# The RWKV-7 chunk scan in 64x64 tiles, with the levels of one chunk pair among the state steps of the pair ahead

### What does this kernel compute?

```python
def frame_step(state, inp):
    r_t, w_t, k_t, v_t, kk_t, a_t = inp
    sa = jnp.einsum("bhvk,bhk->bhv", state, -kk_t)
    state = (state * w_t[:, :, None, :]
             + sa[..., None] * (kk_t * a_t)[:, :, None, :]
             + v_t[..., None] * k_t[:, :, None, :])
    return state, jnp.einsum("bhvk,bhk->bhv", state, r_t)
```

### Which lines change?

- Every block of the scan is stored as a 64x64 tile for each chunk and head: partition half = chunk parity xor head parity, chunk and head pair along the free axis (2 x 4 x 64 columns). The masked zero quarters are gone.
- Every product of the scan is a 64x64 by 64x64 matmul; the four PE transposes of a head pair become products with a 64x64 identity.
- The state is kept as 64x64 tiles, and its decay is a broadcast column in place of a mask block made by GpSimd.
- Level masks are made a level ahead into two buffers; most blocks have two buffers, by pair.
- The state steps of pair cp-1 stand among the levels of pair cp, and the norm and gate of pair cp-2 too. The last pair's steps stand among the first projections.
- The convolution on GpSimd is cut into 16 pieces spread over the levels; the residual input is loaded into another place.

The core of the diff (in the new loop, removed lines are left out):

```diff
+        def cell(n):
+            return ring[:, n * 512:(n + 1) * 512].rearrange("p (c j t) -> p c j t", c=2, j=NJ)
+
+        def cells(n):
+            return [cell(n), cell(n + 1)]
+        state = [ring[:, n * 256:(n + 1) * 256].rearrange("p (j v) -> p j v", j=NJ) for n in range(2)]
+        atm, btm, ktm, vtm, LL, UI, TI, LB, QB, QK = (cells(n) for n in range(1, 21, 2))
+        MT, XI, mv, u0, wt, sa = (cell(n) for n in range(21, 27))
+        tmp_state = ring[:, 27 * 512:27 * 512 + 256].rearrange("p (j v) -> p j v", j=NJ)
...
-                for name, left, right in (("L1", at, bt), ("LT", bt, at), ("MT", kt_, at), ("QB", bt, rt_),
-                                          ("QK", kt_, rt_)):
-                    for par in range(2):
-                        b = fill((name, cp, par))
-                        ch = slice(par * 64, par * 64 + 64)
-                        for j in range(NJ):
-                            last = mm(bank(b, j * P, (j + 1) * P), left[ch, j, cols], right[ch, j, cols],
-                                      start=True, stop=True)
-                        last.then_inc(full[b], 1)
...
+            def half_of(q):
+                return slice(q * C, q * C + C)
+
+            def cell_out(b, q, j):
+                return psum[half_of(q), b * 512 + j * C:b * 512 + (j + 1) * C]
+
+            def products(name, cp, left, right):
+
+                b = [fill((name, cp, c)) for c in range(2)]
+                for j in range(NJ):
+                    for c in range(2):
+                        cc = slice(cp * P + c * C, cp * P + (c + 1) * C)
+                        for par in range(2):
+                            last = mm(cell_out(b[c], c ^ par, j), left[half_of(par), j, cc], right(half_of(par), j, cc),
+                                      start=True, stop=True)
+                        if j == NJ - 1:
+                            last.then_inc(full[b[c]], 1)
+
+            def against(right):
+                return lambda rows, j, cc: right[rows, j, cc]
+
+            def time_major(name, cp, source):
+
+                products(name, cp, source, lambda rows, j, cc: cm[rows, C_ID, :])
+
+            def level_x(cp, lev):
+                pe.wait_ge(lb_ready, cp * NLEV + lev + 1)
+                for c in range(2):
+                    pe.wait_ge(u_ready[c], cp * (NLEV + 1) + lev + 1)
+                    b = fill((("X", lev), cp, c))
+                    for j in range(NJ):
+                        for q in range(2):
+                            last = mm(cell_out(b, q, j), LB[(cp * NLEV + lev) % 2][half_of(q), c, j, :],
+                                      UI[cp % 2][half_of(q), c, j, :], start=True, stop=True)
+                    last.then_inc(full[b], 1)
+
+            def level_u(cp, lev):
+                for c in range(2):
+                    pe.wait_ge(t_ready[c], cp * NLEV + lev + 1)
+                    pe.wait_ge(x_ready[c], cp * NLEV + lev + 1)
+                    b = fill((("U", lev), cp, c))
+                    for j in range(NJ):
+                        for q in range(2):
+                            last = mm(cell_out(b, q, j), TI[cp % 2][half_of(q), c, j, :], XI[half_of(q), c, j, :],
+                                      start=True, stop=True)
+                    last.then_inc(full[b], 1)
+
...
+            def chunk_in(c):
+
+                pe.wait_ge(wt_ready, c // 2 + 1)
+                if c > 0:
+                    pe.wait_ge(st_ready, c)
+                b = fill(("sa", c))
+                for j in range(NJ):
+                    for par in range(2):
+                        last = mm(cell_out(b, c % 2 ^ par, j), wt[half_of(par), c % 2, j, :], state[c % 2][half_of(par), j, :],
+                                  start=True, stop=True)
+                last.then_inc(full[b], 1)
+
+            def chunk_state(c):
+
+                cp = c // 2
+                pe.wait_ge(sa_ready, c + 1)
+                pe.wait_ge(tm_act, 2 * cp + 2)
+                pe.wait_ge(tm_dve, 2 * cp + 2)
+                b = fill(("st", c))
+                for j in range(NJ):
+                    for left, right, start in ((ktm[cp % 2], vtm[cp % 2], True), (btm[cp % 2], sa, False)):
+                        for par in range(2):
+                            q = half_of(c % 2 ^ par)
+                            last = mm(cell_out(b, par, j), left[q, c % 2, j, :], right[q, c % 2, j, :], start=start,
+                                      stop=not start, skip_group_check=True)
+                last.then_inc(full[b], 1)
+
...
+            products("LT", 0, bt, against(at))
+            products("L1", 0, at, against(bt))
...
+            for cp in range(NCP):
+                gn, c0, c1 = cp - 2, 2 * cp - 2, 2 * cp - 1
+                level_x(cp, 0)
                 if cp > 0:
+                    chunk_in(c0)
+                time_major("tm_v", cp, v_)
+                level_u(cp, 0)
+                if cp > 0:
+                    o_bank = fill(("o", c0))
+                    out_of_keys(c0, o_bank, True)
+                    out_of_state(c0, o_bank, False)
+                products("MT", cp, kt_, against(at))
+                level_x(cp, 1)
+                if cp > 0:
+                    chunk_state(c0)
+                if gn >= 0:
+                    scan_squares_sum(gn)
+                level_u(cp, 1)
+                if cp > 0:
+                    out_of_sa(c0, o_bank)
+                key_value(cp)
+                level_x(cp, 2)
+                if cp > 0:
+                    chunk_in(c1)
+                time_major("tm_a", cp, at)
+                if cp == last_cp:
+                    pe.wait_ge(conv_rec, 1)
+                    for j in (0, 1):
                         b = fill(("conv_spread", j))
                         mm(bank(b), mats[:, M_SPREAD + j, :], conv_rms, start=True, stop=True).then_inc(full[b], 1)
+                level_u(cp, 2)
+                if cp > 0:
+                    o_bank = fill(("o", c1))
+                    out_of_state(c1, o_bank, True)
+                products("QK", cp, kt_, against(rt_))
+                level_x(cp, 3)
+                if cp > 0:
+                    chunk_state(c1)
+                if gn >= 0:
+                    scan_spread(gn)
+                    gate_product(gn)
+                level_u(cp, 3)
+                if cp > 0:
+                    out_of_keys(c1, o_bank, False)
+                    out_of_sa(c1, o_bank)
+                if cp < last_cp:
+                    products("LT", cp + 1, bt, against(at))
+                else:
+                    for j in (2, 3):
+                        b = fill(("conv_spread", j))
+                        mm(bank(b), mats[:, M_SPREAD + j, :], conv_rms, start=True, stop=True).then_inc(full[b], 1)
+                level_x(cp, 4)
+                if cp == CONV_SUM_AT:
+                    pe.wait_ge(conv_y, NJ)
+                    b = fill(("conv",))
+                    packed_sums(bank(b), lambda j: pT[:, Q_C + j, :]).then_inc(full[b], 1)
+                if cp < last_cp:
+                    products("L1", cp + 1, at, against(bt))
+                level_u(cp, 4)
+                products("QB", cp, bt, against(rt_))
+                time_major("tm_k", cp, kt_)
+                time_major("tm_b", cp, bt)
+                solved_keys(cp)
+                if cp > 0:
+                    pe.wait_ge(o_ready, 2 * cp)
+                    scan_mean(cp - 1)
 
...
+            pe.wait_ge(y_ready, 2)
+            project(0, 0)
+            chunk_state(NCH - 2)
+            gate_product(last_cp - 1)
+            out_of_sa(NCH - 2, o_bank)
+            project(0, 1)
+            chunk_in(NCH - 1)
...
+                    if lev > 1:
+                        filled(pool, (("X", lev - 2), cp, 1))
+                    elif cp > 0:
+                        filled(pool, (("X", NLEV - 2 + lev), cp - 1, 1))
+                    m = cm[:, C_LEV + lev:C_LEV + lev + 1, :].to_broadcast((P, 2 * NJ, C))
+                    pool.tensor_tensor(LB[(cp * NLEV + lev) % 2].rearrange("p c j t -> p (c j) t"),
+                                       LL[cp % 2].rearrange("p c j t -> p (c j) t"), m, ALU.mult).then_inc(lb_ready, 1)
+                    step = cp * NLEV + lev
+                    for n in range(step * 8 // 7, min((step + 1) * 8 // 7, 4 * NJ)):
+                        conv_piece(n)
```

More of the change, by code:

```diff
@@ L250, in build @@
                 plan(("p", q), q % 4)
+        last_cp = NCP - 1
+        plan2("LT", 0, 6)
+        plan2("L1", 0, 4)
         for cp in range(NCP):
-            for n in range(4):
-                plan(("tm", cp, n), n)
-            for name, b in (("L1", 4), ("LT", 6), ("MT", 0), ("QB", 2), ("QK", 4)):
-                for par in range(2):
-                    plan((name, cp, par), b + par)
-            if cp > 0:
[L258 to L284, removed]
@@ new lines, in build @@
+            plan2("tm_b", cp, 6)
+            plan2("wt", cp, 4)
+            plan(("u0", cp), 6)
```

(191 more changed lines are left out.)

477 lines of the change are left out of this document (219 added, 258 removed).

### Where does the old version spend its time?

One profiled execution on the slowest core, in us unless ns is written; L12 is line 12 of the kernel. 1 busy time (PEld: TensorE's weight loads), 2 busy tenths in 40 slices (PEclk: granted clock), 3 DMA queues, 4 the chain that ended last, 5 costly groups with the idle time before them and its releaser, 6 DMA issues.

```text
span 1611.3 us, 22954 instructions
## 1 busy us (share of the span) xinstructions
PE 1462.8 (91%) x8032; PEld 615.0 (38%) x8033; DVE 520.5 (32%) x1105; ACT 199.1 (12%) x326; POOL 304.3 (19%) x213
## 2 busy tenths in 40 slices
PE   6999988989996699999999978899988898999993
PEld 3444468888744223323323322223322232323320
DVE  1114564575443522223222221213311331223221
ACT  2004221222210000001000100000000000001012
POOL 0000037642450111211111112111211121111111
PEclk9999998999998799999999999999999999999996
DMA  8112000001245689999999999999999999999964
GB/s 346 67 64 79 0 1 1 1 1 52 74 183 198 238 336 405 405 411 407 408 412 406 397 412 404 409 406 411 409 400 410 412 409 402 408 409 405 408 220 128
DMA packets 93434, 457.40 MB, mean 284 GB/s; under 512 B 13662, under 2 KB 13662, under 8 KB 58864
## 3 DMA queue, kind: packets, MB, share of 16 engines
q1 hardware_dynamic: 82768, 437.85, 67.1%
q0 software_dynamic: 10624, 18.96, 5.1%
HBM read 443.98 MB, written 17.37 MB: 286 GB/s over the span
## 4 chain that ended last, share of the span: by engine, by line
PE 60%; SPq 13%; DMA 12%; issue 6%; DVE 4%; PEld 1%; POOL 1%; DVEq 1%; PEldq 1%; ACT 1%; POOLq 0%; ACTq 0%
PE psum L1535 16%; DMA weight_ring<-in_w_gu 10%; PE psum L1583 9%; SPq L382 8%; PE psum L1321 7%; PE psum L1542 6%; SPq L377 4%; PE psum L1591 4%; PE psum L1446 3%; PE psum L1357 2%; PE psum L1365 2%; PEld psum L1321 1%; DMA work_area<-h_scratch,rows_to_gather 1%; DVE weight_ring L750 1%; DVE work_area L750 1%
## 5 line engine op out<-in xcount | busy, mean ns | idle before, releaser
L1535 PE MATMUL psum<-weight_ring,work_area 128*64 128x512 f32 x2048 | 473.8, 605 | 47.3 <-DMA weight_ring<-in_w_gu 44.9
L1535 PEld LDWEIGHTS psum<-weight_ring,work_area 128*64 128x64 f32 x2048 | 137.8, 138 | 354.4 <-issue 255.9
L500 POOL DMA_INDIRECT sum_scratch<-work_area,rows_to_add x64 | 97.5, 1524 | 855.1 <-DVE work_area L758 439.5
L1583 PE MATMUL psum<-weight_ring,work_area 128*64 128x512 f32 x1024 | 243.4, 611 | 1.1 <-DMA weight_ring<-in_w_down 0.9
L754 DVE TENSOR_SCALAR work_area<-psum 128x512 f32<-128x512 f32 (+1 forms) x48 | 31.6, 685 | 529.8 <-PE psum L1558 281.5
L1321 PE MATMUL psum<-work_area,weight_ring 128*128 128x512 f32 x416 | 181.6, 595 | 5.2 <-issue 2.7
L1583 PEld LDWEIGHTS psum<-weight_ring,work_area 128*64 128x64 f32 x1024 | 67.0, 138 | 154.1 <-issue 140.8
L1542 PE MATMUL psum<-weight_ring,work_area 128*32 128x512 f32 x1024 | 123.1, 598 | 0.0
L1321 PEld LDWEIGHTS psum<-work_area,weight_ring 128*128 128x128 f32 x416 | 78.2, 190 | 107.9 <-issue 107.9
L676 ACT ACTIVATE work_area<-psum 128x512 f32<-128x512 f32 x32 | 19.1, 597 | 642.7 <-PE psum L1558 345.2
L496 POOL DMA_INDIRECT work_area<-h_scratch,rows_to_gather x62 | 63.9, 1031 | 36.7 <-issue 18.6
(11 more groups left out here) (213 smaller groups left out, 1270.0 us busy)
## 6 DMA issues: line engine op xcount, KB each, us to landing
weight_ring<-in_w_gu SPq DMA_DIRECT2D x256, 1024.0 KB, 20.4
weight_ring<-in_w_down SPq DMA_DIRECT2D x256, 512.0 KB, 22.9
weight_ring<-in_w_in SPq DMA_DIRECT2D x13, 1024.0 KB, 4.9
work_area<-in_x SPq DMA_DIRECT2D x8, 512.0 KB, 4.7
weight_ring<-in_w_out SPq DMA_DIRECT2D x1, 4096.0 KB, 26.1
sum_scratch<-work_area SPq DMA_DIRECT2D x5, 512.0 KB, 3.6
h_scratch<-work_area SPq DMA_DIRECT2D x4, 512.0 KB, 2.7
work_area<-sum_scratch SPq DMA_DIRECT2D x4, 512.0 KB, 5.3
```

The lines of the kernel that those rows point to most:

```text
L500: pool.indirect_dma_start(dst, bass.IndirectOffsetOnAxis(ap=rows, axis=0), y, None, compute_op=ALU.add).then_inc(s_scat, 16)
L1535: last = mm(half(f, c), xi_a[:, k, :], wgu_sb[:, k, c0:c0 + 512], start=(k == 0), stop=False, skip_group_check=True)
L1583: last = mm(half(f, 7), actT_a[:, k, :], wdn_sb[:, k, f * 512:(f + 1) * 512], start=False, stop=(k == KD - 1), skip_group_check=True)
```

### What were the times without the change?

| | before |
|---|---|
| time, median of 3 (range) | 1616.24 us (1615.06 to 1617.14) |
| profiled execution, time / span | 1613.16 / 1611.3 us |
| TensorE busy, share of span, instructions | 1462.8 us, 91%, 8032 |
| VectorE busy | 520.5 us, 32% |
| ScalarE busy | 199.1 us, 12% |
| GpSimd busy | 304.3 us, 19% |
| data moved, mean rate | 457.40 MB, 284 GB/s |
| level products X, TensorE, whole kernel (L1357) | 320 instructions, 41.4 us |
| level products U, TensorE, whole kernel (L1365) | 320 instructions, 40.6 us |
| level mask on GpSimd (L462) | 20 x 2359 ns |

### What did the forecast say?

TensorE was taken to bound the scan: 39 us of instructions, 4 of norm and gate and 3 of waits make 46 us a pair against 53. Four pairs save 28 us, the end 3: 1616 - 31 = 1585 us, range 1545 to 1630.

### Did it help?

Run time went down by 4.4%.

| | before | after |
|---|---|---|
| time, median | 1615.65 us | 1545.03 us |
| executions | 1611.34 to 1617.14 | 1541.61, 1543.81, 1546.24 |
| ratio after / before, 95% interval | | 0.956 (0.9531 to 0.9589) |
| span of the profiled execution | 1611.3 us | 1539.8 us |
| TensorE busy, instructions | 1462.8 us, 8032 | 1384.1 us, 10000 |

A fourth execution of the changed kernel took 7041.93 us; nothing in the runs explains it, and it is left out of the ratio, though the median above counts it (1543.81 us without it).

The account below looks back on a forecast made before the run.

Parts of the forecast that it names:

- That TensorE bounds the scan, and that the price of a tile decides: Scan: TensorE, busy 54.70 of 60 us in one window, was said to be the limit, and tile cost to decide.
- The count, about 900 instructions in a pair: Scan pair after the change: levels 320, products 160, time-major blocks 128, the rest 290.
- The price, 43 ns an instruction between the bounds 34 and 69: Scan products of 64x64 tiles: estimated at 43 ns each, so 900 x 43 = 39 us a pair.
- The lower bound: Scan products of 64x64 tiles: 34 ns an instruction if all shrank with size.
- The upper bound: Scan products of 64x64 tiles: 69 ns an instruction if issue bound them.
- the anchors: Pitches read from the old kernel's scan: 127 ns for 128x128 products, 69 where outputs alternate between column halves.
- Norm, gate and waits, 4 + 3 us a pair: Rest of a scan pair: 4 us of norm and gate and 3 us of waits beside the 39 us.
- The interleaving wins at most the few idle microseconds: Scan: interleaving the state steps was said to win at most a pair's few idle microseconds.
- 3 us at the end from state steps between projections: End of scan: the last pair's state steps alternating with projections were said to be worth some 3 us.
- The halved copies on ScalarE and VectorE and the level mask made ahead lie off the path: Scan: these copies and the mask were said to lie off the path; no size given.
- All that is won ahead of the experts carries through: Behind the scan: everything, expert weight loads included, starts earlier, so the 31 us gain should reach the end.
- The way to the slow side, 60 ns for small instructions: Scan: if not faster than 60 ns, a pair takes 61 us, kernel near 1645 us; chance of slower 0.25.

### Why was the prediction right in direction and wrong in size?

The main cause of the 71 us: TensorE's 128x128 array takes 64x64 tiles in four quadrants (input half by output half), and neighbours in program order that go to different quadrants run side by side. So a product of 64x64 tiles costs far less than its count suggests. Measured by themselves, at a granted clock of 1.00, f32 matmul instructions came every 115 ns for 128x128 blocks, every 58 ns for 64x64 tiles in one quadrant, every 29 ns in two in turn, and every 15 ns in four. By these prices the levels of a pair went from 160 x 115 ns = 18.4 us to 320 x 29 ns = 9.3 us. In one quadrant alone they would have cost 320 x 58 ns = 18.6 us, as much as before: the smaller tile without overlap wins nothing there. In all, TensorE's busy time of a pair fell from 51.5 to 28.9 us and the pair from 55.7 to 33.4.

- **That TensorE bounds the scan, and that the price of a tile decides:** right. With every level product done twice a pair grew by 9.5 us for 9.3 us of added work, TensorE's idle time stayed near 4 us a pair, and the kernel took 1580.4 us.
- **The count, about 900 instructions in a pair:** right. By the source it is 896; the trace has 914 a pair in the mean of three, with the norm and gate.
- **The price, 43 ns an instruction between the bounds 34 and 69:** this is the term that was mis-sized. 576 instructions at 29 ns and 320 at 15 make 21.5 us a pair, 24 ns each, where the prediction had 39 us. The lower bound halved 69 ns, since half as many columns move. But 69 was itself read too high (next point): it was 55. Half of 55 is 28, the 29 measured with two quadrants in turn. And 55 came from products that alternate between two halves of the array, where 320 of the new instructions go to four quadrants in turn and took 15 ns. The upper bound, 69 ns as a limit of issue, is nothing that the trace showed.
- **How the rows were read:** 69 ns was 3.3 us of busy time over 48 instructions. The note under the table of the kernel before takes this quotient for the pitch, and it is more than that: busy time also holds the latency of each block's last instruction, about 0.27 us. These 48 were three blocks of 16. One of them, and one of 128x128 level products, in the timeline of the kernel before:

```profile
304.75 2.02 PE L1365 MATMUL psum<-weight_ring 128*128 128x128 f32 x16
...
308.43 1.09 PE L1385 MATMUL psum<-weight_ring 128*64 128x128 f32 x16
```

(1.09 - 0.27) / 15 is 55 ns, and (2.02 - 0.27) / 15 is 117 ns where the quotient was 127. For small blocks the tail is a fifth or more of the busy time, so the anchors were too dear in the very direction that hid the gain. A smaller slip went the same way: a pair of the kernel before was read as 53 us from a single distance, where three pairs took 55.7 in the mean.
- **Norm, gate and waits, 4 + 3 us a pair:** too low, the other way. Busy 28.9 less 21.5 leaves 7.4. The products of the norm, the gate and the convolution were busy 6.0 of it, and the rest is for the latency behind blocks and stretches at a lower clock; 4.5 us were idle. The sum 21.5 + 7.4 + 4.5 is the 33.4 measured, against 46 predicted.
- **The interleaving wins at most the few idle microseconds:** small as said, but not only idle time. With the state steps put back behind their own levels the kernel took 1558.1 us, 10 to 13 us more. A pair idled 3.3 us more, and was busy 2.2 us longer at a lower granted clock (0.90 against 0.96). The idle time of the old kernel did not bound this, probably since shorter blocks leave more of the chain of steps uncovered.
- **3 us at the end from state steps between projections:** it did not come. From the last `wt` to the first expert product the kernel before took 116.1 us and the changed one 121.3: 6.8 us were won ahead of the first projection and 12.0 given back behind it. With all state steps put back behind their own levels it was 121.0, so the alternation is worth nothing, and what makes the stretch 5 us longer than before stays open.
- **The halved copies on ScalarE and VectorE and the level mask made ahead lie off the path:** no run tests this by itself. VectorE's busy time fell from 32.1 to 19.5 us a pair while TensorE's idle time went from 4.2 to 4.5, so the copies did not pay in fewer waits; whether copies of the old size would have made the waits longer stays open.
- **All that is won ahead of the experts carries through:** right. The first expert product starts 68.0 us earlier, and the span is 71.5 us shorter.
- **The way to the slow side, 60 ns for small instructions:** it fell. Even in one quadrant alone they took 58 ns, and the kernel with runs of four products in one quadrant still took 1568.6 us, 48 us less than before.
- **Is it only the smaller tile, or the order too?** Both. Runs of four products in one quadrant cost 23.5 us of the gain, though such runs still overlap at their borders (38 ns an instruction, not 58). With the operand products and time-major blocks ordered one chunk after the other, 23 ns apart in place of 15, the kernel took 1546.4 us, not clearly more than 1545.0.

### What carries over to other kernels?

Count small matmuls by quadrant, not by instruction: what matters is how many come to each quadrant, and whether neighbours in program order go to different ones. Take the pitch from first start to first start of neighbouring groups, not from busy time over count, which holds one latency for each block. When an order is changed to take overlap away, check in the start times how much of it is gone. When blocks get shorter, the chain between them shows; put independent work between its links, and look at what the clock does where none is left.

### What did the runs show of the hardware that was not expected?

Behind the longest gap of a pair, in three of the four pairs, TensorE runs at half its clock. The timeline of the kernel after (start us, us, engine, line):

```profile
273.70 0.72 DVE L824 TENSOR_TENSOR weight_ring<-psum,chunk_masks 128x256 f32<-128x256 f32 x2
...
274.56 0.69 PE L1453 MATMUL psum<-chunk_masks,work_area 64*64 64x64 f32 x32 [3.24 <-DVE weight_ring L824]
275.05 0.68 PE L1506 MATMUL psum<-weight_ring 64*64 64x64 f32 x32
...
275.85 1.97 PE L1515 MATMUL psum<-weight_ring 64*64 64x64 f32 x32
```

And its windows there (the number behind the five busy times and counts is the granted clock):

```profile
274.50:275.80 1.30, 1.16 (x64) 1.05 (x64) 0.52 (x2) 0.05 (x1) 1.14 (x2) 0.95 0.00 0
275.80:277.80 2.00, 1.95 (x33) 1.86 (x33) 0.24 (x1) 0.60 (x2) 1.83 (x2) 0.50 0.03 8
277.80:279.50 1.70, 1.70 (x5) 0.50 (x4) 0.00 (x0) 0.60 (x1) 0.39 (x1) 0.62 0.00 0
```

TensorE waits 3.24 us for VectorE, which adds the identity to the next pair's inverse, transposes it and masks `QB` before it frees a bank. After this gap 64 instructions still run at nearly full clock; then the granted clock is 0.50, the 1.2 GHz level, and the `u0` block (L1515) takes 1.97 us. The same place in the other pairs bears this out. Behind a gap of 3.74 us `u0` again takes 1.97 us, at 0.51. Behind one of 3.16 us the clock is 0.50 at once, and `u0` takes 1.65 us. In the last pair the longest gap there is 1.24 us, the clock stays at 1.00, and `u0` takes 1.15 us.

A quadrant order of four gives an instruction every 15 ns, nearly twice the rate of two. And runs of four products in one quadrant come at 38 ns, well under the 58 of one quadrant. The timeline of the kernel with such runs shows why at the borders of its blocks: at 288.97 and 289.07 us the first products of one block start between the last of the block ahead, so the next run's head goes to its quadrant before the last run's tail is through.
